# Expert weights on the diagonal in another order, and extra matmuls behind the last sums, in an eight-core decoder layer

## The edit

Two things. In `weigh` the diagonal is first written as identity times gate, ahead of the wait for the dot; then comes Gelu of the dot, and the diagonal is scaled by it in place. The separate product of Gelu and gate is gone; there are still three ACT operations for each slot. On TensorE each of the sums 119 to 126 (of 0 to 127) is followed by four bf16 products of 512 columns into a PSUM tile that nothing reads any more; they come behind the sum that increments `summed`.

```diff
+AT_END = 9
...
                 last.then_inc(summed, 1)
+                if PIECES * SLOTS - AT_END <= g < PIECES * SLOTS - 1:
+                    for _ in range(4):
+                        pe.matmul(ps["W"][1][:, 0:HALF], ident_b[:], mask[:, 0], start=True, stop=True)
...
             def weigh(g):
 
                 at = act_out[:, g % SLOTS:g % SLOTS + 1]
+                into = diag[g % DIAGS][:]
+                act.wait_ge(gate_ready, g // TOPK + 1)
+                if g >= DIAGS:
+                    act.wait_ge(summed, g - DIAGS + 1)
+                then(act.activation(into, ident_dup[:, 0:T], ACT.Copy, scale=gate[:, g:g + 1]))
                 act.wait_ge(dotted, g + 1)
                 then(act.activation(at, act_in[:, g % SLOTS:g % SLOTS + 1], ACT.Gelu))
-                act.wait_ge(gate_ready, g // TOPK + 1)
-                then(act.activation(at, at, ACT.Copy, scale=gate[:, g:g + 1]))
-                if g >= DIAGS:
-                    act.wait_ge(summed, g - DIAGS + 1)
-                act.activation(diag[g % DIAGS][:], ident_dup[:, 0:T], ACT.Copy, scale=at).then_inc(diag_ready, 1)
+                act.activation(into, into, ACT.Copy, scale=at).then_inc(diag_ready, 1)
```

## The program it belongs to

```python
def peer(h, wq, keys, u_tab, v_tab):
    ...
        s_top, i_top = lax.top_k(sub, PEER_TOPK)
        ...
        eid = i1 * N_KEYS + i2
        g = jax.nn.softmax(sel_s, axis=-1)
        ue = u_tab[eid]
        act = jax.nn.gelu(jnp.einsum("thkd,td->thk", ue, xc), approximate=False)
        ve = v_tab[eid]
        return jnp.einsum("thk,thkd->td", (g * act).astype(xc.dtype), ve)
```

## Where the time went without the edit

| | us |
|---|---|
| median of 3 runs | 588.68 (587.33 to 606.73) |
| profiled execution, its own time | 584.97 |
| span of the slowest core in it | 582.8 |
| spans of all cores | 577.9 to 582.8 |
| PE busy / DVE / ACT / POOL | 431.8 / 313.2 / 230.6 / 170.7 |
| expert sums on PE (L896), 512 records | 200.0 |
| chain that ended last: DMA / PE / DVE / ACT | 41% / 32% / 14% / 6% |

### Profiler output for the unedited kernel

The page is one execution under the profiler, slowest core; times in us unless marked ns, Lnnn a source line. Parts: engine busy times, 40 slices in busy tenths (PEclk is TensorE's granted clock), DMA queues, the critical chain, the costliest instruction groups (busy, mean ns, idle before and its releaser), DMA issues.

```text
span 582.8 us, 5630 instructions; the slowest of 8 cores (577.9 to 582.8 us)
## 1 busy us (share of the span) xinstructions
PE 431.8 (74%) x1750; PEld 202.2 (35%) x1750; DVE 313.2 (54%) x777; ACT 230.6 (40%) x581; POOL 170.7 (29%) x168
## 2 busy tenths in 40 slices
PE   5999998899997677859765855656655866566565
PEld 4797976647653223434210311211210211001000
DVE  3846973244642675744864376385467348443343
ACT  4841366321341275663352235224324222422222
POOL 3010122011541353224434253433323333332300
PEclk8999998999999888788967685765865665655555
DMA  7989754623799999999999999999999999999993
GB/s 225 327 293 315 245 174 151 191 57 144 238 305 329 334 313 335 337 341 336 327 342 338 345 335 344 330 338 328 343 343 336 330 346 335 346 336 338 329 342 113
DMA packets 26445, 172.75 MB, mean 296 GB/s; under 512 B 4016, under 2 KB 4272, under 8 KB 8368
## 3 DMA queue, kind: packets, MB, share of 16 engines
q0 software_dynamic: 18432, 134.23, 67.9%
q1 hardware_dynamic: 7840, 38.04, 19.8%
q10 hardware_dynamic: 144, 0.13, 0.2%
HBM read 171.86 MB, written 0.52 MB: 296 GB/s over the span
## 4 chain that ended last, share of the span: by engine, by line
DMA 41%; PE 32%; DVE 14%; ACT 6%; issue 4%; POOL 1%; SPq 0%; POOLq 0%; DVEq 0%; ACTq 0%
DMA rows<-in_table,expert 37%; PE out_ps L896 8%; PE out_ps L771 7%; DVE rows L1405 5%; PE wide_ps L771 3%; DMA wq_late<-in_wq 3%; PE turn_ps L739 2%; PE turn_ps L863 2%; PE turn_ps L808 2%; PE wide_ps L831 2%; DMA w_kv<-in_w_kv 2%; DVE conv L1183 1%; PE wide_ps L747 1%; PE wide_ps L791 1%; ACT act_out L1092 1%
## 5 line engine op out<-in xcount | busy, mean ns | idle before, releaser
L896 PE MATMUL out_ps<-rows,diag 128*64 128x512 f32 x512 | 200.0, 879 | 122.6 <-ACT diag L1095 122.4
L1405 DVE CUSTOM_DVE_ANT_0 rows<-rows,h 128x1024 f32<-128x1024 f32 x128 | 156.1, 1225 | 137.2 <-DMA rows<-in_table,expert 135.6
L680 POOL DMA_INDIRECT rows<-in_table,expert x128 | 140.1, 1095 | 264.0 <-PE out_ps L896 239.4
L896 PEld LDWEIGHTS out_ps<-rows,diag 128*64 128x64 f32 x512 | 34.3, 175 | 251.0 <-ACT diag L1095 241.6
L1090 ACT ACTIVATE act_out<-act_in 128x1 f32<-128x1 f32 x128 | 26.1, 204 | 240.2 <-DVE act_in L1405 238.3
L1095 ACT ACTIVATE diag<-ident_dup,act_out 128x64 f32<-128x64 f32 x128 | 44.8, 350 | 4.2
L1092 ACT ACTIVATE act_out<-act_out,gate 128x1 f32<-128x1 f32 x128 | 38.0, 297 | 4.3
L685 POOL TENSOR_TENSOR group_r<-group_r,minus_half 128x8 f32<-128x8 f32 x11 | 21.0, 1905 | 63.7 <-DVE group_r L1223 63.7
L771 PE MATMUL out_ps<-w_hi,x_hi 128*128 128x512 f32 x48 | 20.3, 422 | 5.7 <-DVE w_kv_lo L1288 5.7
L739 PE MATMUL turn_ps<-own,w_conv 128*128 128x188 f32 (+2 forms) x160 | 21.5, 295 | 0.2 <-ACT conv_z L941 0.2
L739 PEld LDWEIGHTS turn_ps<-own,w_conv 128*128 128x128 f32 x160 | 21.2, 190 | 1.0 <-issue 0.9
(11 more groups left out here) (198 smaller groups left out, 588.0 us busy)
## 6 DMA issues: line engine op xcount, KB each, us to landing
wq_pair<-in_wq SPq DMA_DIRECT2D x3, 2048.0 KB, 10.2
w_conv<-in_w_conv SPq DMA_DIRECT2D x5, 1024.0 KB, 12.8
x_tok<-in_x_tok SPq DMA_DIRECT2D x8, 512.0 KB, 13.6
w_out<-in_w_out SPq DMA_DIRECT2D x1, 4096.0 KB, 16.1
wq_late<-in_wq SPq DMA_DIRECT2D x2, 2048.0 KB, 14.1
w_kv<-in_w_kv SPq DMA_DIRECT2D x7, 512.0 KB, 13.6
x_t<-in_x_t SPq DMA_DIRECT2D x4, 512.0 KB, 11.8
w_q<-in_w_q SPq DMA_DIRECT2D x1, 2048.0 KB, 16.1
```

The costliest lines, as they stand in the source:

```text
L680: pool.indirect_dma_start(rows[b][:], None, table, bass.IndirectOffsetOnAxis(ap=expert[:, g:g + 1], axis=0)).then_inc(gathered[b], 16)
L896: last = pe.matmul(sum_place(g // SLOTS, half), diag[g % DIAGS][:], rows[ROW_PLACE[g]][:, D + half * HALF:D + (half + 1) * HALF], start=Fa ...
L1405: dve.tensor_tensor_reduce(out=row[:, 0:D], in0=row[:, 0:D], in1=h2[g // SLOTS][:], scale=1.0, scalar=0.0, op0=ALU.mult, op1=ALU.add, accu ...
```

## Measured

The edit hardly moved the run time (-0.33%).

The kernel with the change takes 585.76 us (median of 14 runs, 584.43 to 604.08), the kernel before 587.44 us beside it (14 runs, 586.32 to 606.73). The ratio is 0.9967, 95% interval 0.9956 to 0.9978: 1.9 us faster (587.44 x 0.0033), 1.3 to 2.6 us. The wider ranges come from a few disturbed executions, which the ratio leaves out.

A forecast was written before the change was run, and what follows sets the result against it. Transfers were taken to bound the kernel, so only its end gains: 0.33 + 0.90 = 1.2 us off 588.68 us gives 587.5 us. Weighed about 2 to 1 against 589.9 us, the forecast was 587.4 us, range 584.3 to 590.3.

The forecast's parts named there:

- main case: At the kernel's end: 0.33 us from reordering ACT plus 0.90 us from a faster last sum, 1.2 us gained, 587.5 us.
- the last sum runs at TensorE's higher clock: On PE at the end: added products raise the clock, so the last sum takes 1.08 us, not 1.98; gain 0.90 us.
- open point: On PE between the last sums: the clock mostly holds through about 1.1 us idle per slot; weighed about 2 to 1.
- ScalarE's chain is shorter by one operation: On ACT behind the last dot: only Gelu and the scaling in place follow, not three operations; gain 0.33 us.
- losing case: At the end: the clock falls again, added products delay the last sum, net 1.2 us lost, 589.9 us; about 2 to 1 against.
- One term: On PE in the last slots: sum and four added products take about 3.4 us at the lower clock, the products 1.7 us.
- only after the last gathered row has landed does the chain count: In each slot between gather and sum: time gained is slack while transfers bound the kernel; only the end gains, 0.33 us.

## Afterwards

### Why the prediction was right

The prediction was 587.4 us, 1.2 us below the kernel before, within 2%. Measured were 585.76 us against 587.44 us, 1.9 us less by the ratio (1.3 to 2.6). Direction and both mechanisms of the main case held; the sum was somewhat short of what was measured. Most of the 1.6 us between 587.4 and 585.76 us is no error of the change: the prediction started from 588.68 us for the kernel before, the median of three runs, where fourteen runs gave 587.44 us.

**Main cause: the last sum runs at TensorE's higher clock.** The prediction added 0.90 us for this. Before, the last sum of a core, the work between its last diagonal and the copies out of PSUM, took 1.98 us at 0.50 of full speed, after it 1.08 us. With the added products alone, and ScalarE's order as before, the kernel was 1.4 us faster (0.6 to 2.1), and the time from the start of the last Gelu to the copies out of PSUM fell from 2.99 to 2.09 us, by just 0.90 us. The prediction's open point was whether the clock holds in the idle time of each slot, which it weighed about 2 to 1. In the profiled execution it held on all eight cores, through idle times of up to 2.01 us. That it held on all of them was in part luck: in three other kernels with four products behind each of these sums, one execution each, it fell for one slot on 2 of 24 cores, after 1.93 and 1.81 us of idle time; on one of the two the last sum was still at 1.08 us, on the other, which also had five further copies on ScalarE in every slot, the products held it up by 1.1 us. With one product in place of four the clock rose too and fell again, so that only three of eight cores had the full gain. By the Trainium skill ("TensorE: Matmul & The Clock Gate", "HAM oscillation — how this bites in real kernels") a matmul kernel with bursts of about 2 us and waits of some 3 to 5 us for transfers between them dropped to the lower clock at every wait. The trace of before agrees in this, that sums between waits run at the lower clock, but here shorter waits were enough: its slowest core was at 0.50 from 510 us to the end with sums of 1.97 us and 0.47 to 1.95 us of idle time between them.

**ScalarE's chain is shorter by one operation.** The prediction forecast 0.33 us, as Gelu and one scaling follow the last dot and no product of Gelu and gate. With the reordering alone the time from the last Gelu to the copies went from 2.99 to 2.66 us. From the dot on it nets about 0.28 us, since Gelu starts 1.32 or 1.33 us behind the start of the dot and not 1.27. The kernel with the reordering alone was 0.6 us faster, with an interval from 1.2 us faster to 0.1 us slower.

**The losing case is real, but it was priced too high.** The prediction said that, if the clock falls, products at the lower clock would hold up the last sum by 1.2 us against its start before and by 1.6 us against its earliest start with the new order, a net loss of 1.2 us, 589.9 us. With four products behind the last sum but one alone, half of the cores took 3.50 to 3.93 us from the last Gelu to the copies. That is 0.5 to 0.9 us more than the 2.99 us before; the hold-up itself, from the earliest start of the last sum (0.63 us after Gelu, as in the whole change), was 1.3 us on all four, and on three of them the clock rose within the last sum and gave part of it back. The other half, held up by 0.7 to 1.0 us but with the last sum at 1.08 us, took 2.51 to 2.74 us, less than before, and the kernel was 0.9 us faster than before (2.0 us faster to 0.2 us slower). So a loss shows on single cores and was not shown in the kernel's time. One term was too small: a sum and its four products were put at 3.4 us at the lower clock, and measured 3.72 us from start to start, 1.91 for the sum and 1.81 for the products (577.18, 579.09, 580.90). The prediction took half of a stretch of two sums, 3.41 us, as the length of one at the lower clock, but in that stretch the clock had already risen: it is at 0.50 from 502 to 504 us and at 0.78 from 504 to 506 us.

**The step that was too broad: "only after the last gathered row has landed does the chain count".** From about slot 24 of a core's 128 this holds: with five further one-column copies on ScalarE in every slot, 1.2 us more for each, the hundred later slots lost nothing, as the transfers are busy 0.99 of the time. But up to slot 24 the same copies delayed the dots by 10.5 us, of which 8.9 were left at the last slot, and the kernel became 11 us slower than with the copies in the last slot alone. ScalarE then delays the choice of the next experts, and from 160 to 260 us the transfers fall from 0.99 to 0.87 of the time. How much of this comes from the longer chain and how much from ScalarE's busy time is not shown. The reordering takes no operation from ScalarE: from 160 to 260 us it is busy 48.3 to 51.4 us before and 48.1 to 50.7 us after on the eight cores, with the transfers at 0.96 to 0.99 in both.

**A cost that was overlooked.** The prediction took the reordering as a gain behind each dot. But there are 12 table loads ahead of Gelu on a core, 1.28 us each. Before they could run while the dot was still being made; after, 4 to 6 of them waited for it, and ScalarE sat idle for 6.3 to 7.4 us in all ahead of them, against 0.2 us before. In the first slot Gelu starts 2.60 us after the start of the dot, against 1.26 us. There is no such load in the last slot. What the others cost the kernel is not shown.

**What stays open.** The end accounts for 0.90 + 0.28 = 1.2 us, just below the lower end of what was measured, 1.3 us. Whether the missing 0.1 to 1.4 us are a gain of the reordering in the early slots was not shown. The dot of slot 18 starts 76.3 to 76.7 us behind that of slot 0 in five kernels with the new order (all but the one with five copies in every slot), and 76.9 and 77.5 us behind it in the two with the old one (medians of eight cores, one execution each). But the dot of slot 127 starts 420.4 to 423.7 us behind that of slot 0 with the new order, and 419.0 and 421.5 us with the old one, so nothing of that is seen at the end.

### What to carry to other kernels

In a kernel bound by transfers look for two places where a shorter chain still counts: behind the last arrival, and where the transfers are not yet saturated. What doesn't need the last arrival can be done ahead of it, at the same engine time. If TensorE idles between arrivals, its last product can be running at the lower clock, as here at 1.98 us and not 1.08. Matmuls without a reader can bring the clock up, but they have to begin some slots ahead and end before the last product is ready, or they delay it. Look at every core: the clock can still fall for a slot on one of them. And look at where a table load stands when its operation moves behind another one.

### What was unexpected of the hardware

- On the slowest core before, TensorE's clock stayed at 0.50 from 510 us on, although PE never idled for more than 1.95 us between two sums of 1.97 us. With one added product of 512 columns it fell after idle times of 1.56 to 2.86 us on seven cores, and held through others of up to 1.87 us. With four it held through idle times of up to 2.01 us, and fell after 1.93 and 1.81 us on two cores of other runs. So in these runs the length of a single idle time does not tell whether it falls.
- With the new order Gelu starts 1.32 or 1.33 us after the start of the last dot, against 1.26 or 1.27 us with the old one. The cause is not shown: in both ScalarE had been idle for over 1.5 us.
- Four products behind a sum take 0.96 us from start to start at the higher clock (560.27 to 561.23) and 1.81 us at the lower (579.09 to 580.90).
- A table load ahead of Gelu ran before the dot was ready as long as Gelu came first in its slot, and could wait for the dot once a copy stood ahead of it (0.2 against 6.3 to 7.4 us of idle time ahead of twelve loads).
